# Moving the HGRN lower bounds from VectorE to GpSimd, and one diagonal to a later round

## The chip, the cores and the metric

One of the eight cores of a Trainium2 chip runs the whole program. The time is that of the device in microseconds, and the kernel before is given as the median of 3 runs. The engines are named as the profile names them: PE is TensorE, PEld its weight loads, DVE is VectorE, ACT is ScalarE, POOL is GpSimd and SP is SyncE, which issues most of the DMAs.

## The reference

Two layers of a hybrid backbone run over 128 context tokens and 128 latent tokens (`g` = 0 and 1) that share the weights; everything is float32. A layer first mixes tokens in three branches and then runs a mixture of 16 experts. Two of the three branches matter here. Branch C (HGRN2) needs a lower bound for its forget gates:

```python
lb_cum = jnp.cumsum(jax.nn.softmax(hgrn_lb_logits, axis=1), axis=1)   # (2 directions, DEPTH=2, 512)
lb_all = lb_cum - lb_cum[:, :1]
...
f_f = lb_l[0] + (1.0 - lb_l[0]) * jax.nn.sigmoid(cf_f)
f_b = lb_l[1] + (1.0 - lb_l[1]) * jax.nn.sigmoid(cf_b)
```

So for layer 0 the bound is zero and for layer 1 it is the second share of a softmax over two values. Branch A (mLSTM) needs, for each head, decay matrices and their row maxima:

```python
b = jnp.cumsum(fc, axis=-1)
dmat = jnp.where(causal, b[..., :, None] - b[..., None, :] + ic[..., None, :], -jnp.inf)
m_t = jnp.maximum(b + m[..., None], jnp.max(dmat, -1))
```

## The kernel before, in words

The token mixing of a layer is written as one loop over 72 quarters. The input projection has 18 chunks `c` of 512 columns; a chunk has four quarters, two for each token group `g`, and a quarter is 4 of the 8 partial products of one projection (`q = 4c + 2g + part`, L904). Each engine has its own program that walks the same 72 quarters. Into the quarters the branches are woven as rounds: `H_ROUNDS` (branch C) and `T_ROUNDS` (branches A and B). `plan` gives each round a quarter, and `in_order` issues the rounds of a quarter ahead of its projection work.

Before PE runs its part of round n it waits until ACT, DVE and POOL have each counted round n-1 (`t_act`, `t_dve`, `t_pool`; `h_...` for branch C). An engine with nothing to do in a round adds one to its count.

The rounds the change touches, with their quarters (the same in both layers and both kernels):

- q = 6 `gates`, q = 7 `forget`, q = 8 `cumsum` of branch A. After the last, POOL builds `diagonal(ig, 0)`: two 128x512 products of the identity with the columns of `ig`, written to `dg`. PE multiplies them with ones in the round `max`, g = 0, at q = 10 (L794).
- The lower bounds, at `LB_AT` = 8: the logits lie in `lb_e` (two directions by two layers by 512 columns). At q = 8 DVE takes their maximum into `lb_m` (L1544) and subtracts it (L1546, twice), at q = 9 ACT takes Exp (L1224), at q = 10 DVE adds (L1550), at q = 11 ACT takes Ln and Exp (L1227, L1228), at q = 12 DVE multiplies and scales (L1553, L1554) into `lb`. The round `silu`, g = 0, at q = 13 reads `lb` on DVE (L1391).
- `state` (q = 28) and `norm_state` (q = 30): PE reads other contents of `dg`. On POOL the round `norm_state` then builds `diagonal(ig, 1)` (L1786).
- `gate`, g = 0, at q = 33: ACT and DVE make a sigmoid and DVE multiplies it in (L1504). `max`, g = 1, at q = 34: PE reads `diagonal(ig, 1)` (L794). POOL and DVE also run `level` rounds of branch C here, one a quarter (L344, L1778).

SP issues the load of the logits in layer 0 at 36.66 us and in layer 1 at 756.56 us of the profiled execution.

Of the kernel before, what the change touches and what calls it, by code (L numbers as in the profile page):

```python
# [179 lines left out]
LB_AT = 8  # L180
H_AT = plan(H_ROUNDS, 0, h_needs)
T_AT = plan(T_ROUNDS, 6, t_needs)
assert max(H_AT + T_AT) < TURN_AT and T_AT[0] <= LB_AT and LB_AT + 4 < H_AT[H_ROUNDS.index(("silu", 0, 0))]

assert all(ready_quarter(12 + j, 0) - 1 > (H_AT[-3] if j < 4 else T_AT[T_ROUNDS.index(("gate", 1, 0))]) for j in range(6))

# [2 lines left out]
def build(nc, dram, out):  # L189
    ctx = ExitStack()  # L190
    with ctx:
# [200 lines left out]
        exp_c = sem("exp_c")  # L392
        lb_max = sem("lb_max")
        lb_exp = sem("lb_exp")
        lb_sum = sem("lb_sum")
        rows_added = sem("rows_added")
        cols_filled = sem("cols_filled")
        x_ready = sem("x_ready")
# [683 lines left out]
        def _(act):  # L1082
# [15 lines left out]
            for l in range(DEPTH):  # L1098
# [118 lines left out]
                for q in range(QUARTERS):  # L1217
                    if q == TURN_AT + 2:
                        branch_out(0)
                        branch_out(1)  # L1220
                        sum_rows()
                    if q == LB_AT + 1:
                        act.wait_ge(lb_max, l + 1)
                        act.activation(lb_e, lb_e, ACT.Exp).then_inc(lb_exp, 1)  # L1224
                    if q == LB_AT + 3:
                        act.wait_ge(lb_sum, l + 1)
                        link(act.activation(lb_m, lb_m, ACT.Ln))  # L1227
                        act.activation(lb_m, lb_m, ACT.Exp, scale=-1.0).then_inc(lb_exp, 1)  # L1228
                    in_order(h_round, t_round, q)
                    c, g = q // 4, (q // 2) % 2  # L1230
                    if q in (4 * BK + 3, 4 * BV + 3):

                        which = "na_k" if c == BK else "na_v"
                        act.wait_ge(proj_read, proj(l, c, 0))
                        act.dma_start(out[which][l].rearrange("h t n -> t h n"),
                                      ch[:, 0, c, :].rearrange("p (h n) -> p h n", h=NAH)).then_inc(kv_stored, 16)
                    if q % 2 and c >= 12:

                        act.wait_ge(proj_read, proj(l, c, g))
                        v = ch[:, g, GATE_BUF[c - 12], :]  # L1240
                        act.activation(sig, v, ACT.Exp, scale=-1.0).then_inc(sig_exp, 1)  # L1241
                        act.wait_ge(sig_plus, l * 12 + ((c - 12) * 2 + g + 1))
                        link(act.activation(sig, sig, ACT.Ln))
                        link(act.activation(v, sig, ACT.Exp, scale=-1.0))
# [77 lines left out]
        def _(dve):  # L1322
# [16 lines left out]
            for l in range(DEPTH):  # L1339
# [41 lines left out]
                def h_round(n):  # L1381
                    kind, g, i = H_ROUNDS[n]
                    dve.wait_ge(h_pe, l * NH + (n + 1))
                    if kind == "prep":
# [2 lines left out]
                        ts(hsig, hsig, 1.0, LN_MAX, ALU.add, ALU.min).then_inc(h_plus, 1)  # L1387
                        dve.sem_inc(h_dve, 1)
                    elif kind == "silu":
                        dve.wait_ge(h_exp, l * (3 * G) + (2 * g + 2))  # L1390
                        link(stt(out=h_tmp, in0=h_sig, scalar=1.0, in1=lb[:, :, :], op0=ALU.subtract, op1=ALU.mult))  # L1391
                        stt(out=ch[:, g, CF_F:CF_B + 1, :], in0=h_sig, scalar=TINY, in1=h_tmp, op0=ALU.max, op1=ALU.subtract)
# [143 lines left out]
                for q in range(QUARTERS):  # L1536
                    if q == T_AT[0]:
                        dve.wait_ge(ldata_loaded, l * 16 + 16)
                    in_order(h_round, t_round, q)
                    if q == LB_AT:  # L1540

                        assert DEPTH == 2
                        dve.wait_ge(lb_loaded, l * 16 + 16)
                        link(tt(lb_m, lb_e[:, :, 0, :], lb_e[:, :, 1, :], ALU.max))  # L1544
                        for j in range(DEPTH):
                            ins = tt(lb_e[:, :, j, :], lb_e[:, :, j, :], lb_m, ALU.subtract)  # L1546
                        ins.then_inc(lb_max, 1)
                    if q == LB_AT + 2:
                        dve.wait_ge(lb_exp, l * 2 + 1)
                        tt(lb_m, lb_e[:, :, 0, :], lb_e[:, :, 1, :], ALU.add).then_inc(lb_sum, 1)  # L1550
                    if q == LB_AT + 4:
                        dve.wait_ge(lb_exp, l * 2 + 2)
                        link(tt(lb_m, lb_m, lb_e[:, :, 1, :], ALU.mult))  # L1553
                        link(ts(lb[:, :, :], lb_m, l_("past")[:, 1:2], None, ALU.mult))  # L1554
                    c, g = q // 4, (q // 2) % 2
                    if q % 2:
                        if g:
# [198 lines left out]
        def _(pool):  # L1756
            tt = pool.tensor_tensor
            pool.wait_ge(const_loaded, 16)
            for l in range(DEPTH):
# [29 lines left out]
                def t_round(n):  # L1789
                    kind, g, i = T_ROUNDS[n]  # L1790
                    pool.wait_ge(t_pe, l * NT + (n + 1))
                    if kind == "cumsum":

                        pool.wait_ge(t_dve, l * NT + (n + 1))
                        diagonal(ig, 0).then_inc(t_pool, 1)
                    elif kind == "norm_state":

                        diagonal(ig, 1).then_inc(t_pool, 1)
                    elif kind == "max":
                        pool.wait_ge(t_dve, l * NT + (n + 1))  # L1800
                        tt(mt[:, :, g, :], bc[:, :, g, :], mx[:, :, g, :], ALU.add)
# [25 lines left out]
                    else:  # L1827
                        pool.sem_inc(t_pool, 1)

                for q in range(QUARTERS):  # L1830
                    in_order(h_round, t_round, q)
                    c, g = q // 4, (q // 2) % 2
                    if q % 2 and c >= 12:

                        pool.wait_ge(sig_exp, l * 12 + ((c - 12) * 2 + g + 1))
                        pool.sem_inc(pool_tick, 1)
                        pool.tensor_scalar(sig, sig, 1.0, LN_MAX, ALU.add, ALU.min).then_inc(sig_plus, 1)  # L1837
# [148 lines left out]
```

## Time and profile before

| | |
|---|---|
| median of 3 runs | 1497.89 us (1495.55 to 1498.15) |
| the profiled execution's own time | 1497.89 us |
| its span | 1496.0 us |
| mean granted TensorE clock | 0.984 of full speed |
| busy share: PE, DVE, ACT, POOL | 94%, 40%, 17%, 10% |
| DMA | 379.80 MB, mean 254 GB/s |

The span runs from the first to the last instruction of the profiled execution; 1.9 us of its time lie outside. An engine's busy time counts its instructions from start to end. In a row of the timeline the first number is the start in us from the span's start, the second how long the merged row lasts, and the brackets at its end give how long the engine was idle before it and what released it. Idle time of an engine that nobody waits for costs nothing.

### The profile page before, as it was taken

What the parts mean: (1) busy time and instruction counts of PE and PEld (TensorE: products, weight loads), DVE (VectorE), ACT (ScalarE), POOL (GpSimd) and SP (SyncE); (2) the same over time, 40 slices, a digit from 0 to 9 for tenths busy, and PEclk for the clock granted to TensorE, in tenths of its full rate; (3) what the DMA queues carried; (4) which work ended last, traced back from release to release, by engine and by line L of the source; (5) the groups of instructions that cost most, each with busy time, mean ns of one, the idle gap of its engine ahead of it and who ended that gap; (6) DMA issues with size and microseconds to landing.
All of it is one profiled execution on the core that took longest, in us unless ns stands there. A gap on an engine that the chain in (4) does not pass through costs nothing. (4 is left out here: it accounts for less than half of the span.)

```text
span 1496.0 us, 17330 instructions
## 1 busy us (share of the span) xinstructions
PE 1399.9 (94%) x6534; PEld 688.3 (46%) x6534; DVE 598.1 (40%) x1110; ACT 251.2 (17%) x468; POOL 151.0 (10%) x130
## 2 busy tenths in 40 slices
PE   5999989999999899999989999999999989999994
PEld 2445445444445444444434554544444544444441
DVE  1353444331135444334454443443213444434435
ACT  0131220222201111111113121112230111111110
POOL 0113160112100000000001313301120000000000
PEclk9899999999999999999999999999999999999997
DMA  9754545635523999999774444544345099999992
GB/s 383 295 229 164 199 161 190 242 129 234 229 111 123 386 379 390 389 370 391 321 299 189 189 149 153 190 186 172 137 168 233 2 364 385 392 376 387 385 395 93
DMA packets 40255, 379.80 MB, mean 254 GB/s; under 512 B 7946, under 2 KB 12170, under 8 KB 17292
## 3 DMA queue, kind: packets, MB, share of 16 engines
q1 hardware_dynamic: 31776, 375.83, 63.2%
q10 hardware_dynamic: 8428, 3.29, 0.8%
q8 instruction: 33, 0.54, 0.1%
q14 instruction: 18, 0.15, 0.0%
HBM read 374.76 MB, written 4.33 MB: 253 GB/s over the span
## 5 line engine op out<-in xcount | busy, mean ns | idle before, releaser
L904 PE MATMUL psum<-ring,hT 128*128 128x512 f32 x1152 | 522.9, 603 | 12.4 <-DVE rows L1571 6.6
L904 PEld LDWEIGHTS psum<-ring,hT 128*128 128x128 f32 x1152 | 214.7, 193 | 255.5 <-issue 247.4
L1015 PE MATMUL psum<-ring,tbuf 128*64 128x256 f32 x2048 | 234.8, 382 | 4.8 <-DVE tbuf L1691 4.8
L1015 PEld LDWEIGHTS psum<-ring,tbuf 128*64 128x64 f32 x2048 | 144.9, 138 | 111.0 <-issue 41.2
L1042 PE MATMUL psum<-ring,tbuf 128*64 128x512 f32 x512 | 116.9, 598 | 0.9 <-ACT tbuf L1295 0.9
L1565 DVE TENSOR_TENSOR ch<-psum,bias_ring 128x512 f32<-128x512 f32 x68 | 46.8, 689 | 167.9 <-PE psum L904 167.9
L1697 DVE TENSOR_SCALAR tbuf<-tbuf 128x256 f32<-128x256 f32 x32 | 9.4, 294 | 213.1 <-ACT tbuf L1285 213.1
L1718 DVE TENSOR_TENSOR ch<-ch,psum 128x512 f32<-128x512 f32 x128 | 79.4, 682 | 17.1 <-PE psum L1053 13.1
L928 PE MATMUL psum<-ring,tbuf 128*128 128x512 f32 x192 | 82.9, 593 | 0.0
L1837 POOL TENSOR_SCALAR ldata<-ldata 128x512 f32<-128x512 f32 x24 | 46.1, 1920 | 284.5 <-ACT ldata L1241 284.5
L1786 POOL TENSOR_TENSOR tbuf<-const,sm 128x512 f32<-128x512 f32 x16 | 20.4, 1293 | 493.8 <-DVE sm L1447 466.9
L1053 PE MATMUL psum<-tbuf 64*128 64x512 f32 x256 | 63.6, 615 | 1.6 <-ACTq L522 1.6
L1001 PE MATMUL psum<-ch,tbuf 128*64 128x512 f32 x256 | 62.0, 605 | 2.4 <-DVE tbuf L1678 2.3
L1042 PEld LDWEIGHTS psum<-ring,tbuf 128*64 128x64 f32 x512 | 33.9, 136 | 61.3 <-issue 59.9
L928 PEld LDWEIGHTS psum<-ring,tbuf 128*128 128x128 f32 x192 | 36.3, 190 | 45.1 <-issue 45.0
L942 PE MATMUL psum<-ring,hT 128*128 128x512 f32 x128 | 55.8, 594 | 1.4 <-ACT hT L1251 1.4
L1698 DVE RECIPROCAL tbuf<-tbuf 128x256 f32<-128x256 f32 x32 | 56.1, 1753 | 1.1
L344 POOL TENSOR_TENSOR hbuf<-hbuf 128x512 f32<-128x512 f32 x28 | 44.4, 1587 | 78.2 <-PE psum L750 78.2
L1691 DVE COPY tbuf<-psum 128x512 f32<-128x512 f32 x32 | 22.1, 691 | 74.9 <-PE psum L676 74.9
L344 DVE TENSOR_TENSOR hbuf<-hbuf 128x512 f32<-128x512 f32 x28 | 21.5, 768 | 60.5 <-PE psum L750 60.5
L750 PEld LDWEIGHTS psum<-hbuf 128*128 128x128 f32 x256 | 34.0, 191 | 24.7 <-issue 13.8
L1291 ACT ACTIVATE tbuf<-psum 128x256 f32<-128x256 f32 x32 | 12.3, 384 | 180.9 <-PE psum L1026 180.9
(268 smaller groups left out, 1219.4 us busy)
## 6 DMA issues: line engine op xcount, KB each, us to landing
ring<-in_stream SPq DMA_DIRECT2D x162, 2048.0 KB, 9.6
bias_ring<-in_b_in SPq DMA_DIRECT2D x36, 256.0 KB, 8.1
ldata<-in_ldata SPq DMA_DIRECT2D x2, 2329.0 KB, 24.0
ch<-in_stream SPq DMA_DIRECT2D x2, 2048.0 KB, 25.2
hbuf<-in_ln SPq DMA_DIRECT2D x4, 1024.0 KB, 7.3
hbuf<-row_mem SPq DMA_DIRECT2D x4, 1024.0 KB, 6.4
hbuf<-in_stream SPq DMA_DIRECT2D x1, 2048.0 KB, 8.2
tbuf<-in_stream SPq DMA_DIRECT2D x1, 2048.0 KB, 11.5
```

Of the source, the lines that this page charges most:

```text
L344: return engine.tensor_tensor(v, v, other.unsqueeze(3).to_broadcast([P, 2, W // (2 * half), half]), ALU.mult)
L904: mm = pe.matmul(bank(PJ + g), hT[:, k, g * P:(g + 1) * P], w[:, k, :], start=(k == 0), stop=(k == KT - 1))
L928: mm = pe.matmul(bank(BR_BANK[g] + hf), brT[:, b % 2, k, g * P:(g + 1) * P], w[:, k, hf * W:(hf + 1) * W], start=(k == 0), stop=(k == BT - 1))
L942: mm = pe.matmul(bank(2 * hf + g), hT[:, k, g * P:(g + 1) * P], w[:, k, :], start=(k == 0), stop=(k == KT - 1))
L1001: mm = pe.matmul(psum[halves_of[hf], 2, :], e_pick[:, g, :], h2tok[:, g, hf * W:(hf + 1) * W], start=(g == 0), stop=(g == 1))
L1015: mm = pe.matmul(psum[halves_of[hf], j, 0:FE // 2], xgT[:, k, :], w_up(j)[:, k, hf * (FE // 2):(hf + 1) * (FE // 2)], start=(k == 0), stop ...
L1042: mm = pe.matmul(psum[halves_of[hf], 5, :], ehidT[:, (k % 2) * P + (k // 2) * CAP:(k % 2) * P + (k // 2) * CAP + CAP], w_down[:, k, hf * W ...
L1053: pe.matmul(bank(SPREAD[g][hf]), e_selT[halves_of[hf], g, :], e_out[halves_of[hf], :], start=True, stop=True)\
L1565: ins = tt(ch[:, g, c if c < 12 else GATE_BUF[c - 12], :], bank(PJ + g), bias_ring[:, c % RING, :], ALU.add)
L1698: mlink(dve.reciprocal(esig, esig))
L1718: tt(yh, yh, bank(SPREAD[g][hf]), ALU.add).then_inc(spread_added, 1)
L1837: pool.tensor_scalar(sig, sig, 1.0, LN_MAX, ALU.add, ALU.min).then_inc(sig_plus, 1)
```

## The change

The lower bounds leave their five places in DVE's and ACT's loops. DVE keeps the maximum alone and takes it at the start of q = 8, ahead of the round `cumsum`. The subtractions, the sum, the product and the scaling are issued by POOL, in one function `lower_bounds` that POOL runs at q = 8 ahead of the rounds of that quarter; ACT runs its three activations in one stretch at q = 8, also ahead of that quarter's rounds. A new semaphore `lb_top` hands the maximum to POOL, and `lb_ready` hands `lb` to DVE's `silu`. POOL now builds a diagonal in whatever round stands just before a `max`: for g = 0 that is `cumsum` as before, for g = 1 it is `gate` of g = 0 in place of `norm_state`, with a wait on DVE's count of that round.

```diff
@@ ACT @@
-                    if q == LB_AT + 1:
+                    if q == LB_AT:
                         act.wait_ge(lb_max, l + 1)
                         act.activation(lb_e, lb_e, ACT.Exp).then_inc(lb_exp, 1)
-                    if q == LB_AT + 3:
                         act.wait_ge(lb_sum, l + 1)
                         link(act.activation(lb_m, lb_m, ACT.Ln))
                         act.activation(lb_m, lb_m, ACT.Exp, scale=-1.0).then_inc(lb_exp, 1)
@@ DVE @@
                     elif kind == "silu":
+                        if g == 0:
+                            dve.wait_ge(lb_ready, l + 1)
...
+                    if q == LB_AT:
+
+                        dve.wait_ge(lb_loaded, l * 16 + 16)
+                        tt(lb_m, lb_e[:, :, 0, :], lb_e[:, :, 1, :], ALU.max).then_inc(lb_top, 1)
                     in_order(h_round, t_round, q)
-                    if q == LB_AT:
-
-                        assert DEPTH == 2
-                        dve.wait_ge(lb_loaded, l * 16 + 16)
-                        link(tt(lb_m, lb_e[:, :, 0, :], lb_e[:, :, 1, :], ALU.max))
-                        for j in range(DEPTH):
-                            ins = tt(lb_e[:, :, j, :], lb_e[:, :, j, :], lb_m, ALU.subtract)
-                        ins.then_inc(lb_max, 1)
-                    if q == LB_AT + 2:
-                        dve.wait_ge(lb_exp, l * 2 + 1)
-                        tt(lb_m, lb_e[:, :, 0, :], lb_e[:, :, 1, :], ALU.add).then_inc(lb_sum, 1)
-                    if q == LB_AT + 4:
-                        dve.wait_ge(lb_exp, l * 2 + 2)
-                        link(tt(lb_m, lb_m, lb_e[:, :, 1, :], ALU.mult))
-                        link(ts(lb[:, :, :], lb_m, l_("past")[:, 1:2], None, ALU.mult))
@@ POOL @@
-                    if kind == "cumsum":
+                    nxt = T_ROUNDS[n + 1] if n + 1 < NT else None
+                    if nxt and nxt[0] == "max":
 
                         pool.wait_ge(t_dve, l * NT + (n + 1))
-                        diagonal(ig, 0).then_inc(t_pool, 1)
-                    elif kind == "norm_state":
-
-                        diagonal(ig, 1).then_inc(t_pool, 1)
+                        diagonal(ig, nxt[1]).then_inc(t_pool, 1)
...
+                def lower_bounds():
+
+                    assert DEPTH == 2
+                    pool.wait_ge(lb_top, l + 1)
+                    for j in range(DEPTH):
+                        ins = tt(lb_e[:, :, j, :], lb_e[:, :, j, :], lb_m, ALU.subtract)
+                    ins.then_inc(lb_max, 1)
+                    pool.wait_ge(lb_exp, l * 2 + 1)
+                    tt(lb_m, lb_e[:, :, 0, :], lb_e[:, :, 1, :], ALU.add).then_inc(lb_sum, 1)
+                    pool.wait_ge(lb_exp, l * 2 + 2)
+                    link(tt(lb_m, lb_m, lb_e[:, :, 1, :], ALU.mult), pool_tick)
+                    link(pool.tensor_scalar(lb[:, :, :], lb_m, l_("past")[:, 1:2], None, ALU.mult), lb_ready)
+
                 for q in range(QUARTERS):
+                    if q == LB_AT:
+                        lower_bounds()
                     in_order(h_round, t_round, q)
```

What stands in a row on POOL at the start of layer 0, before. The two L1786 pairs are the diagonals of `ig` and of `mx` for g = 0, L1801 and L1802 belong to the round `max`:

```order
L1786 ISA [waits t_pe,const_loaded,ldata_loaded]
L1786 TENSOR_TENSOR tbuf<-const,sm 128x512 [waits t_dve,t_pe]
L1786 TENSOR_TENSOR tbuf<-const,sm 128x512
L1801 TENSOR_TENSOR sm<-sm 128x2x4 [waits h_pe,t_dve,t_pe]
L1802 TENSOR_TENSOR sm<-ldata,sm 128x2x4
L1786 TENSOR_TENSOR tbuf<-const,sm 128x512 x2
```

And the same place on POOL in the changed kernel, where L1825 to L1831 are the lower bounds and L1778 is the diagonal:

```order
L1825 ISA [waits t_pe,const_loaded,ldata_loaded]
L1825 TENSOR_TENSOR ch<-ch 128x2x512 [waits lb_top]
L1825 TENSOR_TENSOR ch<-ch 128x2x512
L1828 TENSOR_TENSOR ch<-ch 128x1024 [waits lb_exp]
L1830 TENSOR_TENSOR ch<-ch 128x1024 [waits lb_exp]
L1831 TENSOR_SCALAR lb<-ch,ldata 128x1024 [waits pool_chain]
L1778 TENSOR_TENSOR tbuf<-const,sm 128x512 [waits pool_chain,t_dve,t_pe]
L1778 TENSOR_TENSOR tbuf<-const,sm 128x512
L1791 TENSOR_TENSOR sm<-sm 128x2x4 [waits h_pe,t_dve,t_pe]
```

Five wide instructions, two of which wait for ACT, now stand ahead of the first diagonal.

On POOL around the rounds `norm_state` to `max` of g = 1, layer 0, before. The first L1786 pair is `diagonal(ig, 1)`, L1768 to L1778 are branch C's rounds `turn` and `level`:

```order
L1786 TENSOR_TENSOR tbuf<-const,sm 128x512 [waits t_pe,h_pe]
L1786 TENSOR_TENSOR tbuf<-const,sm 128x512
L1768 TENSOR_TENSOR hbuf<-hbuf 128x512 [waits h_act,h_pe]
L344 TENSOR_TENSOR hbuf<-hbuf 128x512 [waits h_pe,hgrn_stored]
L1778 TENSOR_TENSOR hbuf<-hbuf 128x512
L344 TENSOR_TENSOR hbuf<-hbuf 128x256x2 [waits t_pe,h_pe]
L1778 TENSOR_TENSOR hbuf<-hbuf 128x256
L1801 TENSOR_TENSOR sm<-sm 128x2x4 [waits t_dve,t_pe]
```

The same place in the changed kernel, with the line numbers of the changed file (L1760 is L1768 of before, L1770 is L1778, L1778 is L1786, L1791 is L1801):

```order
L1760 TENSOR_TENSOR hbuf<-hbuf 128x512 [waits t_pe,h_pe,h_act]
L344 TENSOR_TENSOR hbuf<-hbuf 128x512 [waits h_pe]
L1770 TENSOR_TENSOR hbuf<-hbuf 128x512
L1778 TENSOR_TENSOR tbuf<-const,sm 128x512 [waits t_dve,t_pe]
L1778 TENSOR_TENSOR tbuf<-const,sm 128x512
L344 TENSOR_TENSOR hbuf<-hbuf 128x256x2 [waits h_pe]
L1770 TENSOR_TENSOR hbuf<-hbuf 128x256
L1791 TENSOR_TENSOR sm<-sm 128x2x4 [waits t_dve,t_pe]
```

The diagonal has moved past `turn` and the first wide `level`, waits for DVE's count of `gate`, and stands ahead of the next `level`.

## Rows read from the trace of the kernel before

**Rows 1.** the page's first part: busy us (share of the span) and instructions

```profile
PE 1399.9 (94%) x6534; PEld 688.3 (46%) x6534; DVE 598.1 (40%) x1110; ACT 251.2 (17%) x468; POOL 151.0 (10%) x130
```

**Rows 2.** PE's timeline, layer 0 (start us, us, engine line op)

```profile
66.38 7.11 PE L904 MATMUL psum<-ring,hT 128*128 128x512 f32 x16
73.33 1.88 PE L794 MATMUL psum<-tbuf,const 128*128 128x512 f32 x4
```

**Rows 3.** PE by line, 73 to 185 us (busy us, mean ns, idle before)

```profile
L904 PE MATMUL psum<-ring,hT 128*128 128x512 f32 x178 | 79.8, 594 | 0.0
...
L807 PE MATMUL psum<-values,tbuf 128*128 128x129 f32 x16 | 2.2, 279 | 0.9 <-DVE values L1563 0.9
```

**Rows 4.** POOL's timeline, layer 0

```profile
67.35 3.85 POOL L1786 TENSOR_TENSOR tbuf<-const,sm 128x512 f32<-128x512 f32 x2 [66.92 <-DVE sm L1447]
...
81.14 2.03 POOL L1786 TENSOR_TENSOR tbuf<-const,sm 128x512 f32<-128x512 f32 x2
```

**Rows 5.** DVE's timeline, layer 0

```profile
66.21 0.69 DVE L1565 TENSOR_TENSOR ch<-psum,bias_ring 128x512 f32<-128x512 f32 x1 [1.15 <-PE psum L904]
66.82 0.17 DVE L1446 COPY sm<-psum 128x16 f32<-128x16 f32 x1
...
67.11 1.22 DVE L1544 TENSOR_TENSOR ch<-ch 128x1024 f32<-128x1024 f32 x1
68.36 3.92 DVE L1546 TENSOR_TENSOR ch<-ch 128x1024 f32<-128x1024 f32 x2
```

**Rows 6.** ACT's timeline, layer 0

```profile
72.32 1.91 ACT L1224 ACTIVATE ch<-ch 128x2048 f32<-128x2048 f32 x1 [7.53 <-DVE ch L1546]
...
81.00 1.06 ACT L1227 ACTIVATE ch<-ch 128x1024 f32<-128x1024 f32 x1 [1.10 <-DVE ch L1550]
82.08 1.06 ACT L1228 ACTIVATE ch<-ch 128x1024 f32<-128x1024 f32 x1
```

**Rows 7.** POOL by line and shape, whole run (busy us, mean ns, idle before)

```profile
L1837 POOL TENSOR_SCALAR ldata<-ldata 128x512 f32<-128x512 f32 x24 | 46.1, 1920 | 284.5 <-ACT ldata L1241 284.5
...
L1816 POOL TENSOR_TENSOR ch<-tbuf 128x512 f32<-128x512 f32 x4 | 5.1, 1266 | 0.3
...
L1802 POOL TENSOR_TENSOR sm<-ldata,sm 128x8 f32<-128x8 f32 x4 | 0.8, 199 | 0.0
```

**Rows 8.** PE's timeline, 20 to 50 us, before and after an idle stretch

```profile
22.75 7.13 PE L904 MATMUL psum<-ring,hT 128*128 128x512 f32 x16 [0.22 <-DVE hT L1359]
...
41.59 8.78 PE L904 MATMUL psum<-ring,hT 128*128 128x512 f32 x15 [2.19 <-ACT hT L1094]
```

**Rows 9.** granted clock by stretch (the column PEclk)

```profile
42.00:46.00 4.00, 4.00 (x6) 1.52 (x6) 0.00 (x0) 0.00 (x0) 0.00 (x0) 0.52 0.95 403
46.00:50.00 4.00, 4.00 (x11) 1.82 (x10) 0.69 (x1) 0.00 (x0) 0.00 (x0) 1.00 1.03 436
...
197.00:200.00 3.00, 2.49 (x6) 1.25 (x7) 2.75 (x5) 0.63 (x1) 0.88 (x1) 1.00 0.00 0
```

**Rows 10.** PE's timeline around `max`, g = 1, layer 0

```profile
197.51 1.95 PE L794 MATMUL psum<-tbuf,const 128*128 128x512 f32 x4 [2.02 <-issue]
199.30 3.60 PE L904 MATMUL psum<-ring,hT 128*128 128x512 f32 x8
```

**Rows 11.** DVE's timeline at the same place

```profile
196.34 1.07 DVE L1504 TENSOR_TENSOR ch<-tbuf 128x512 f32<-128x512 f32 x1 [1.36 <-ACT tbuf L1193]
```

**Rows 12.** POOL's timeline at the same place

```profile
175.01 2.04 POOL L1786 TENSOR_TENSOR tbuf<-const,sm 128x512 f32<-128x512 f32 x2 [13.44 <-PE psum L819]
...
195.57 1.28 POOL L344 TENSOR_TENSOR hbuf<-hbuf 128x512 f32<-128x512 f32 x1 [1.43 <-PE psum L750]
```

**Rows 13.** PE's timeline around `max`, g = 1, layer 1

```profile
925.27 2.60 PE L794 MATMUL psum<-tbuf,const 128*128 128x512 f32 x4 [2.02 <-issue]
927.66 4.69 PE L904 MATMUL psum<-ring,hT 128*128 128x512 f32 x8
```

**Rows 14.** PE's timeline, layer 1, `max` of g = 0

```profile
804.63 1.88 PE L794 MATMUL psum<-tbuf,const 128*128 128x512 f32 x4
```

More of the change, by code:

```diff
@@ L182 @@
 T_AT = plan(T_ROUNDS, 6, t_needs)
-assert max(H_AT + T_AT) < TURN_AT and T_AT[0] <= LB_AT and LB_AT + 4 < H_AT[H_ROUNDS.index(("silu", 0, 0))]
+assert max(H_AT + T_AT) < TURN_AT and T_AT[0] <= LB_AT < H_AT[0]
 assert all(ready_quarter(12 + j, 0) - 1 > (H_AT[-3] if j < 4 else T_AT[T_ROUNDS.index(("gate", 1, 0))]) for j in range(6))
@@ L394, in build @@
         lb_exp = sem("lb_exp")
+        lb_top = sem("lb_top")
         lb_sum = sem("lb_sum")
+        lb_ready = sem("lb_ready")
         rows_added = sem("rows_added")
```

## The prediction

> **What bounds the kernel now.** I read the page's first part, then PE's timeline in the stretch of the change, then the rows of that stretch for POOL, DVE and ACT, and last PE around the other place that the diff names. PE is busy for 1399.9 of 1496.0 us, DVE for 598.1 and POOL for 151.0 [rows 1], so the question in every place is whether PE waits there. It does not at the lower bounds: the sixteen projection products that start at 66.38 run until 73.5, and the product of `max`, g = 0, starts at 73.33, in the tail of the last of them [rows 2]. From 73 to 185 us the 178 projection products wait for nothing, and of the branch products one waits 0.9 us [rows 3]. So PE has no idle time there that a lighter DVE could give back, and a wait put in front of it would be paid in full.
>
> What PE needs at 73.33 is POOL's diagonal. POOL has it from 67.35 to 71.20 [rows 4]. PE's slack is therefore 73.33 - 71.20 = 2.1 us, and that is all the room the change has. ACT is idle for 7.5 us before its Exp [rows 6].
>
> **Part 1, the lower bounds ahead of the diagonal (q = 8).** POOL now issues two subtractions, the sum, the product and the scaling before the diagonal, and stands still while ACT takes Exp and then Ln and Exp. All of it is in series. Nothing of it lies beside other work on POOL, and behind it queue first the diagonal, for which PE waits at q = 10, and then everything on PE.
>
> Start: DVE can take the maximum when the projection's addition is through; the copy that had that place starts at 66.82, and the maximum takes 1.22 [rows 5], so it is done at 68.04. A hand-over from DVE to POOL costs 0.15 (DVE's `ig` is ready at 67.02 + 0.18 = 67.20, POOL starts at 67.35 [rows 4]; the 0.18 is the length of L1447, the row between those shown). POOL starts at 68.2.
>
> A wide instruction on POOL: the trace has no elementwise row of 1024 columns there. At 512 contiguous columns a TENSOR_TENSOR takes 1.266 us, at 8 columns 0.199 [rows 7]. That is 2.1 ns a column, and 2.35 at 1024; twice the 512 row is 2.53. I take 2.45. The bounds are 2.03, the time of two uncontended diagonal halves of 512 columns, and 3.85, the same two while DVE worked beside them [rows 4]. The scaling is a TENSOR_SCALAR with one operation; the row with two operations at 512 columns takes 1.92 [rows 7], so at 1024 it is 3.84 if the operations cost nothing apart and 1.92 if they cost half each. I take 2.9, the middle, since no row is nearer to one end.
>
> The Trainium skill (GPSIMD Engine Reference, 3.1 Elementwise) gives 4497 ns for an add of 2048 float32 columns. Halved that is 2.25, and the sum with it would be about 1.5 us less for the whole kernel; the 1.266 of this trace is above that rate, and I stay with the trace.
>
> The chain from 68.2: two subtractions 4.9; hand-over 0.1 and ACT's Exp 1.91 [rows 6]; hand-over 0.15 and the sum 2.45; hand-over 0.1 and Ln and Exp 2.14 (81.00 to 83.14 [rows 6]); hand-over 0.15 and the product 2.45; its own wait 0.05 and the scaling 2.9; its own wait 0.05 and the diagonal 2.03 [rows 4]; hand-over to PE 0.1. Together 19.5, so PE starts `max` at 87.7 in place of 73.33: **14.4 us** of waiting. In layer 1 the product starts at 804.63 [rows 14], 731.30 later, with the same instructions ahead of it, and nothing in the chain depends on the layer: again 14.4. The logits' load has landed in both layers (13 to 14 us after issues at 36.7 and 756.6, against 66.8 and 798.1), so taking the maximum ahead of `cumsum` adds no wait. `cumsum` itself is now 1.2 us later on DVE, which is covered by the chain on POOL. With the bounds of the wide instructions the wait is 11.8 (four at 2.03, the scaling at 1.92) to 22.7 (four at 3.85, the scaling at 3.84, the diagonal at 3.85).
>
> **What DVE sheds** is the subtraction pair of 3.92 [rows 5] and three shorter instructions a layer. I cost that at nothing: PE has no wait on DVE there [rows 3]. ACT's work is the same in amount; its three activations and `prep` behind them are through at about 86, before PE goes on.
>
> **The clock after the wait.** After an idle stretch PE ran slow here: fifteen products from 41.59 took 8.78 us where sixteen took 7.13 from 22.75 [rows 8], and the granted clock was 0.52 (the lower of the two levels, 1.2 GHz) from 42 to 46 us and 1.00 from 46 [rows 9]. Fifteen at the full rate are 6.68, so this cost 2.1 us. A 14 us wait is longer than the one before that row. I take 2.1 for each layer, with bounds of 0 (the clock is kept) and 4.2 (twice as long a slow stretch).
>
> **Part 2, `diagonal(ig, 1)` in the round `gate`.** Before, POOL built it at 175.01 [rows 12], 22 us ahead of its use. PE's `max`, g = 1, starts at 197.51 after 2.02 us of idleness [rows 10], just behind DVE's product of `gate`, which ends at 197.41 [rows 11]: that product is what PE waits for. Now the diagonal starts behind this very product: hand-over 0.15, 2.04 for the pair, hand-over 0.1, so PE starts at 199.7, **2.2 us** later. POOL's `level` work, which ran from 195.57 [rows 12], waits behind the diagonal too, but the next PE round that needs it comes a quarter later (3.60 of projection [rows 10]) and POOL's 2.3 us for it fit. Bounds: 2.0 and 4.0 (a contended pair, 3.85). Layer 1 has the same idleness of 2.02 [rows 13]: again 2.2. There the clock fell at this wait: the same products took 2.60 and 4.69 instead of 1.95 and 3.60 [rows 10, 13], 1.7 us, while layer 0 kept it (1.00 [rows 9]). With a wait of 4.2 us I expect the fall in layer 0 too: 1.7, with bounds of 0 and 2.1; in layer 1 it is already in the time.
>
> **Sum.** 2 x 14.4 + 2 x 2.1 + 2 x 2.2 + 1.7 = 39.1 us on the profiled execution's own 1497.89 us, which is also the median: **1537 us**, slower by 2.6%. With every term at its bound it is 1525.5 and 1562. A measurement of this kernel can tell about 0.2% (3 us) from no change.
>
> **The rivals.**
>
> *The clock is kept* through the waits. For it: layer 0 kept it through 2.02 us of idleness [rows 9]. Against it: an idle time of 2.19 beside a slow stretch [rows 8] and the fall of layer 1 [rows 13]. Time: 1497.9 + 28.8 + 4.4 = 1531.
>
> *POOL and DVE slow each other all along.* The first diagonal took 3.85 beside DVE's subtractions and 2.03 alone at 81.14 [rows 4]. If every wide POOL instruction of the chain ran at that rate, each layer would lose 4 x 1.4 + 1.8 = 7.4 more, and 1.8 at `gate`: 1537 + 18.4 = 1555. Against it: in the chain DVE has only one addition that reads PSUM and one scaling of `prep`, since it waits for PE otherwise. The Trainium skill (GPSIMD Engine Reference, 8. Key points) says the two engines share SBUF interfaces and contend when DVE reads two SBUF inputs; by that rule the chain would run uncontended here, as I have it.
>
> *The other side: DVE was the bound, and PE gains.* If PE's pace up to the round `silu` (q = 13) were set by DVE, shedding at least 3.92 a layer [rows 5] would give 1490. The place that decides is q = 10: POOL would have to have chain and diagonal ready by 73.33, that is in 5.1 us from 68.2. The two subtractions alone take 4.9, or 4.1 at the lower bound. Against it also stands that PE waits for nothing there [rows 3].
>
> *Part of the wait is given back later*, where PE waits for a transfer that goes on meanwhile. The ring has three slots, each loaded when PE frees it, and PE does not wait for them in this stretch [rows 3]; the waits of 2.02 at `gate` hang on work that PE itself starts. If both were given back, 1533; if more, down to 1520.
>
> **Chances.** The forecast 0.77, the clock kept 0.10, the contended POOL 0.06, something given back 0.04, the other side 0.03. The range runs from 1528 to 1549: below it lie the other side, a large return and the lowest ends of POOL's rates; above it the contended case. Faster by over 0.2% 0.02, within 0.2% 0.02 (the other side with a gain too small to see), slower by over 0.2% 0.96.
>
> **What the changed profile would show.** On PE, an idle time of about 14 us ahead of `max`, g = 0, in both layers, ended by POOL's second diagonal half. On POOL, four TENSOR_TENSOR of about 2.45 and a TENSOR_SCALAR between 1.9 and 3.8 in front of it. The granted clock near 0.5 for some 4 us after it. At `max`, g = 1, 4.2 us of idleness, ended by POOL and no longer by DVE. Equal stretches elsewhere, the experts above all. The forecast is wrong if `max`, g = 0, starts within 5 us of its old place, if POOL's instructions lie outside 2.0 to 3.9, or if a later stretch is shorter than before.

## The result, and the profile after

The changed kernel takes 1540.78 us (median of 4 runs, 1537.88 to 1541.80), the kernel before, run beside it, 1498.02 us. The ratio is 1.0286, with an interval of 1.0270 to 1.0303: slower by 42.8 us. The profiled execution took 1537.58 us with a span of 1535.8, which is 39.8 more than the span of before. The page's first part, which answers to [rows 1]:

```profile
PE 1406.4 (92%) x6534; PEld 693.7 (45%) x6534; DVE 591.1 (38%) x1100; ACT 250.9 (16%) x468; POOL 170.9 (11%) x140
```

POOL has ten instructions and 19.9 us more, DVE ten instructions and 7.0 us less. PE has as many instructions as before and 6.5 us more busy time: the same work takes longer on it. The windows further down show that a part of the loss is clock and not idleness.

**The first place, `max` of g = 0.** POOL's timeline after, layer 0 (start, length, engine, line, operation; in brackets the idle time before it and its releaser; L1825 to L1831 are the lower bounds, L1778 the diagonal):

```profile
66.62 4.65 POOL L1825 TENSOR_TENSOR ch<-ch 128x1024 f32<-128x1024 f32 x2 [66.18 <-DVE ch L1545]
73.29 2.34 POOL L1828 TENSOR_TENSOR ch<-ch 128x1024 f32<-128x1024 f32 x1 [2.02 <-ACT ch L1226]
77.88 2.34 POOL L1830 TENSOR_TENSOR ch<-ch 128x1024 f32<-128x1024 f32 x1 [2.25 <-ACT ch L1229]
80.45 3.31 POOL L1831 TENSOR_SCALAR lb<-ch,ldata 128x1024 f32<-128x1024 f32 x1 [0.23 <-POOL ch L1830]
84.01 2.04 POOL L1778 TENSOR_TENSOR tbuf<-const,sm 128x512 f32<-128x512 f32 x2 [0.25 <-POOL lb L1831]
```

And PE's timeline after, the rows that answer to [rows 2] and [rows 14], layer 0 and then layer 1:

```profile
64.87 7.11 PE L906 MATMUL psum<-ring,hT 128*128 128x512 f32 x16
86.19 3.36 PE L796 MATMUL psum<-tbuf,const 128*128 128x512 f32 x4 [14.21 <-POOL tbuf L1778]
89.39 7.03 PE L906 MATMUL psum<-ring,hT 128*128 128x512 f32 x16
...
819.48 7.11 PE L906 MATMUL psum<-ring,hT 128*128 128x512 f32 x16
840.80 3.75 PE L796 MATMUL psum<-tbuf,const 128*128 128x512 f32 x4 [14.21 <-POOL tbuf L1778]
844.35 8.25 PE L906 MATMUL psum<-ring,hT 128*128 128x512 f32 x16
852.52 1.92 PE L695 MATMUL psum<-ring,scZ 128*32 128x512 f32 x16
```

Read the two together. POOL's rows follow one another from 66.62 to 86.05 with gaps that only ACT's activations and two waits of POOL on itself leave, and PE starts 0.14 us behind the last. From the projection's start to the product of `max` it took 73.33 - 66.38 = 6.95 us before, and takes 86.19 - 64.87 = 21.32 after, in both layers: 14.37 us a layer.

**The second place, `max` of g = 1.** PE's timeline after, layer 0 and then layer 1, answering to [rows 10] and [rows 13]:

```profile
208.67 1.17 PE L752 MATMUL psum<-hbuf 128*128 128x128 f32 x8
214.16 3.75 PE L796 MATMUL psum<-tbuf,const 128*128 128x512 f32 x4 [4.31 <-POOL tbuf L1778]
217.70 4.11 PE L906 MATMUL psum<-ring,hT 128*128 128x512 f32 x8
...
961.29 1.17 PE L752 MATMUL psum<-hbuf 128*128 128x128 f32 x8
966.78 3.38 PE L796 MATMUL psum<-tbuf,const 128*128 128x512 f32 x4 [4.32 <-POOL tbuf L1778]
970.00 3.60 PE L906 MATMUL psum<-ring,hT 128*128 128x512 f32 x8
```

The wait of 2.02 has become one of 4.3, and its releaser is now POOL. **The clock** behind both places in layer 0, from the windows of the changed kernel (stretch, its length, then PE, PEld, DVE, ACT and POOL busy, granted clock, share and GB/s of the DMAs):

```profile
72.00:86.00 14.00, 0.00 (x0) 0.00 (x0) 2.45 (x2) 7.66 (x6) 9.98 (x5) 0.62 0.02 7
86.00:90.00 4.00, 3.81 (x6) 1.81 (x7) 0.41 (x1) 0.00 (x0) 0.04 (x1) 0.62 0.02 4
90.00:97.00 7.00, 7.00 (x23) 2.76 (x26) 3.06 (x6) 0.00 (x0) 2.36 (x4) 1.00 0.00 0
...
214.00:218.00 4.00, 3.84 (x5) 1.81 (x6) 0.05 (x1) 0.63 (x1) 1.83 (x3) 0.50 0.00 0
218.00:222.00 4.00, 4.00 (x12) 1.81 (x12) 2.87 (x5) 0.00 (x0) 0.85 (x3) 0.91 0.00 0
```

And behind the first place in layer 1:

```profile
841.00:845.00 4.00, 4.00 (x5) 1.62 (x6) 0.41 (x1) 0.00 (x0) 0.00 (x0) 0.50 0.00 0
845.00:849.00 4.00, 4.00 (x9) 1.63 (x8) 2.51 (x5) 0.00 (x0) 1.20 (x3) 0.78 0.00 0
```

The clock falls while PE stands idle, and PE's first work afterwards runs at the lower level (0.50, 1.2 GHz) before the clock is back at 1.00 (2.4 GHz). How long it stays low differs. A mean of 0.62 over 4 us is 3 us at 0.50 and 1 at 1.00. Read like that, it is low until about 89.0 at the first place in layer 0, 2.8 us behind the start of `max`; until about 846.8 in layer 1, 5.9 us behind it; and until about 218.7 at the second place in layer 0, 4.6 us behind it.

### The profile page after: what moved, and what is told of

It reads as the page before. It is cut to its first block and busy times, and to the rows that moved or that the text cites. A ratio compares the mean times of both kernels' runs of the same rounds, so it can differ in the third digit from the quotient of the medians.

```text
span 1535.8 us, 17336 instructions
## 1 busy us (share of the span) xinstructions
PE 1406.4 (92%) x6534; PEld 693.7 (45%) x6534; DVE 591.1 (38%) x1100; ACT 250.9 (16%) x468; POOL 170.9 (11%) x140
## 5 line engine op out<-in xcount | busy, mean ns | idle before, releaser
L1825 POOL TENSOR_TENSOR ch<-ch 128x1024 f32<-128x1024 f32 x4 | 9.3, 2349 | 470.4 <-DVE ch L1545 470.4
L796 PE MATMUL psum<-tbuf,const 128*128 128x512 f32 x32 | 22.0, 825 | 37.0 <-POOL tbuf L1778 37.0
```

## The experiments

Ten kernels ran. Each is compared with the kernel before on the same chip.

**The two parts, one at a time.** The first is the changed kernel with the second part undone:

```diff
-                    nxt = T_ROUNDS[n + 1] if n + 1 < NT else None
-                    if nxt and nxt[0] == "max":
+                    if kind == "cumsum":
                         pool.wait_ge(t_dve, l * NT + (n + 1))
-                        diagonal(ig, nxt[1]).then_inc(t_pool, 1)
+                        diagonal(ig, 0).then_inc(t_pool, 1)
+                    elif kind == "norm_state":
+                        diagonal(ig, 1).then_inc(t_pool, 1)
```

> The changed kernel with diagonal(ig, 1) back in the round norm_state; the lower bounds stay in one block on POOL. My theory: the wait of 14.4 us a layer at max, g = 0, and the slow clock behind it stay, and the two waits at max, g = 1, fall back from 4.3 to 2.0 us, with 2 us of slow clock in layer 0: 1533 to 1536 us. Rival, that the move of the diagonal costs nothing and all of the loss is the bounds: 1541.

Measured: 1532.17 us (1530.51 to 1537.16) against 1498.88, ratio 1.0238 (1.0211 to 1.0266), a little below the range that I had expected. The wait at `max`, g = 1, is back at 2.02 in layer 0, and the product behind it runs at the full rate:

```profile
213.09 1.95 PE L796 MATMUL psum<-tbuf,const 128*128 128x512 f32 x4 [2.02 <-issue]
```

The second is the kernel before with the same edit the other way round, the second part alone:

> The kernel before with diagonal(ig, 1) moved to the round gate and nothing else. My theory: 2.3 us more of waiting a layer and some 2 us of slow clock in layer 0: 1503 to 1505 us, and with e1's part it adds up to the whole. Rival, that the diagonal is covered: 1498.

Measured: 1504.60 (1503.76 to 1506.82), ratio 1.0038 (1.0023 to 1.0053). PE's timeline of the second, layer 0:

```profile
199.96 3.46 PE L794 MATMUL psum<-tbuf,const 128*128 128x512 f32 x4 [4.32 <-POOL tbuf L1786]
```

The same wait of 4.3 as in the full change, with the lower bounds untouched. The parts cost 33.3 and 5.7 us, 39.0 together, against 42.8 for both; the intervals of the two differences (about 4 and 2 us either way) cover the rest, so the parts add up.

**Is it the diagonal's place on POOL alone?** The changed kernel with POOL's block behind the rounds of q = 8; ACT's block stays ahead of them:

```diff
 for q in range(QUARTERS):
-                    if q == LB_AT:
-                        lower_bounds()
                     in_order(h_round, t_round, q)
+                    if q == LB_AT:
+                        lower_bounds()
```

> The changed kernel, but POOL issues the rounds of q = 8 (with the first diagonal) ahead of the block of the lower bounds; ACT still runs its three activations ahead of its rounds of q = 8. Theory A, two engines hold PE: the diagonal is ready at about 70, but PE waits for ACT's count, which comes behind Ln and Exp at about 81: the wait falls from 14.4 to about 7.7 us a layer, 1526 to 1529 us. Theory B, POOL's order alone holds PE: no wait at q = 10 is left, 1504 to 1510 us.

Measured: 1526.35 (1523.41 to 1527.36), ratio 1.0184 (1.0160 to 1.0208). The diagonal, the activation and PE's product of this kernel, from the timelines of POOL, ACT and PE:

```profile
66.61 2.04 POOL L1778 TENSOR_TENSOR tbuf<-const,sm 128x512 f32<-128x512 f32 x2 [66.18 <-DVE sm L1450]
...
78.73 1.06 ACT L1229 ACTIVATE ch<-ch 128x1024 f32<-128x1024 f32 x1
...
78.81 3.78 PE L796 MATMUL psum<-tbuf,const 128*128 128x512 f32 x4 [7.19 <-ACTq L1204]
```

The diagonal is there at 68.65, and PE still waits until 78.81, for ACT. ACT only counts the round `cumsum`, but in its program that count stands behind the block, and PE starts 0.08 us after ACT's last activation does. Two engines were in PE's way, and taking one out gives back half of the wait.

**Both out of the way.** The same kernel with ACT's block also behind the rounds:

```diff
+                    in_order(h_round, t_round, q)
                     if q == LB_AT:
                         act.wait_ge(lb_max, l + 1)
                         ...
-                    in_order(h_round, t_round, q)
```

> The changed kernel with the block of lower bounds behind the rounds of q = 8 on both POOL and ACT. Neither the diagonal nor ACT's count then waits for the block. My theory: max, g = 0, is on time, but the block still holds POOL (to about 86) and ACT's prep (to about 85), so POOL's part of max and its second diagonal come at 89 and PE waits about 7 us at decay, g = 0, instead: 1520 to 1526 us. Rival, that the order at q = 8 is the whole cause: 1504 to 1508 us, which is the moved diagonal(ig, 1) alone.

Measured: 1525.61 (1524.04 to 1525.82) against 1500.36, ratio 1.0169 (1.0153 to 1.0186). PE's timeline, layer 0:

```profile
72.61 1.88 PE L796 MATMUL psum<-tbuf,const 128*128 128x512 f32 x4
...
89.85 3.75 PE L796 MATMUL psum<-tbuf,const 128*128 128x512 f32 x4 [6.65 <-POOL tbuf L1778]
```

and the first of the three POOL instructions that end in that product's diagonal:

```profile
87.35 0.20 POOL L1791 TENSOR_TENSOR sm<-sm 128x8 f32<-128x8 f32 x1 [0.41 <-DVE sm L1456]
```

`max` starts on time, and the wait moves to the next product that needs a diagonal, that of `mx`. POOL builds it at 87.67; before, it was begun at 81.14 [rows 4]. Again two engines hold it at nearly the same time. POOL is through with the scaling at 86.95 (83.64 + 3.31), and then waits 0.41 for DVE. DVE's work on `max` ends at 87.20, because it stands behind the scaling of `prep` (82.43 to 84.22), and that waits for `prep` on ACT, behind ACT's block. Whether the block stands ahead of the rounds or behind them, 17 us in one piece (66.62 to 83.76 in the changed kernel), on engines that walk their rounds in order, is longer than the distance between two rounds of branch A.

**The work on POOL, but in pieces.** POOL's three pieces stand behind the rounds of q = 8, 10 and 12, ACT's two at q = 9 and 11 as before, and `diagonal(ig, 1)` stays in `norm_state`:

```diff
                     in_order(h_round, t_round, q)
+                    if q in (LB_AT, LB_AT + 2, LB_AT + 4):
+                        lower_bounds((q - LB_AT) // 2)
```

> The lower bounds on POOL as in the changed kernel, but in three pieces behind the rounds of q = 8, 10 and 12, with ACT's activations back at q = 9 and 11; diagonal(ig, 1) in norm_state. My theory: the same work on the slower engine costs nearly nothing when no diagonal stands behind it; ACT's prep comes 1 to 2 us later, which may cost 0 to 1 us a layer: 1498 to 1501 us. Rival, that wide work on POOL costs by itself (contention with DVE, longer level rounds): over 1505. Rival on the other side, that the 7 us which DVE sheds a layer are worth something: under 1495.

Measured: 1500.96 (1498.75 to 1506.52, ten runs), ratio 1.0024 (1.0010 to 1.0039). PE's timeline, layer 0, then DVE's row of `silu`:

```profile
71.27 1.88 PE L796 MATMUL psum<-tbuf,const 128*128 128x512 f32 x4
...
83.09 1.95 PE L796 MATMUL psum<-tbuf,const 128*128 128x512 f32 x4 [1.22 <-POOL tbuf L1779]
...
96.27 1.50 PE L678 MATMUL psum<-const,ch 128*128 128x128 f32 x12 [0.93 <-issue]
...
93.08 1.23 DVE L1395 SCALAR_TENSOR_TENSOR hbuf<-hbuf,lb 128x1024 f32<-128x1024 f32 x1 [6.58 <-POOLq L477]
```

and POOL's row of the scaling:

```profile
90.08 2.85 POOL L1836 TENSOR_SCALAR lb<-ch,ldata 128x1024 f32<-128x1024 f32 x1 [0.23 <-POOL ch L1835]
```

All five wide instructions run on POOL, and DVE sheds the same ten instructions as in the changed kernel. The loss is 1.5 to 5.8 us by the interval, in place of 33. What is left are two short waits a layer: at 83.09 for the diagonal of `mx`, and at 96.27 behind `silu`, which DVE can only start at 93.08, when POOL has scaled `lb` (90.08 + 2.85). The first hangs on ACT: its Exp runs when POOL has subtracted, and `prep` of branch C stands behind it, so that DVE scales `prep` 5.23 us after `max` starts and not 2.57, and branch A's work of `max` stands behind that on DVE. So the work on POOL costs little and its place nearly everything; and the relief of DVE gained nothing that can be measured, since the ratio is above 1 and not below.

**The place, without the engine.** The same block at the same place, but on DVE, with `diagonal(ig, 1)` in `norm_state`:

```diff
                     if q == LB_AT:
                         dve.wait_ge(lb_loaded, l * 16 + 16)
-                        tt(lb_m, lb_e[:, :, 0, :], lb_e[:, :, 1, :], ALU.max).then_inc(lb_top, 1)
+                        link(tt(lb_m, lb_e[:, :, 0, :], lb_e[:, :, 1, :], ALU.max))
+                        ...
+                        link(ts(lb[:, :, :], lb_m, l_("past")[:, 1:2], None, ALU.mult))
                     in_order(h_round, t_round, q)
```

> The same block of lower bounds ahead of cumsum, with the same waits for ACT, but all its elementwise work on DVE; diagonal(ig, 1) in norm_state. It separates place from engine. My theory: the block takes 11.7 us from 66.8, then cumsum and the diagonal: max, g = 0, is 7.8 us late in place of 14.4, and the clock falls all the same (1.5 to 3 us a layer): 1516 to 1520 us, so that of the bounds' loss a bit more than half is the place and the rest the slower engine. Rival, that the engine is the whole cause: 1500 or less.

Measured: 1514.06 (1512.65 to 1518.74) against 1498.20, ratio 1.0109 (1.0074 to 1.0144). PE's and DVE's timelines, layer 0:

```profile
78.71 3.75 PE L796 MATMUL psum<-tbuf,const 128*128 128x512 f32 x4 [7.12 <-POOL tbuf L1784]
...
73.94 1.22 DVE L1550 TENSOR_TENSOR ch<-ch 128x1024 f32<-128x1024 f32 x1 [2.21 <-ACT ch L1229]
75.20 0.75 DVE L1551 TENSOR_SCALAR lb<-ch,ldata 128x1024 f32<-128x1024 f32 x1
```

Now `cumsum` on DVE, and with it the diagonal, stands behind the block, and PE waits 7.1 us. The time is below the 1516 to 1520 that I had expected: `max` is 7.3 us late (14.23 from the projection's start, 6.95 before) and not 7.8. Of the 14.2 us of waiting in the changed kernel, half is the place alone and half the slower engine in it. The times agree: 15.9 us here against 33.3 with the block on POOL.

The Trainium skill (GPSIMD Engine Reference, 4.1 Engine selection) calls GpSimd about half as fast on elementwise work with two inputs and "roughly line-rate" with one. The first agrees: 2.34 us on POOL for the instruction that takes 1.22 here on DVE. The second doesn't: the scaling reads one tensor and takes 2.85 on POOL while DVE is idle (the spread version), against 0.75 on DVE, 3.8 times as long. The measurement decides.

**The clock's share.** The changed kernel with sixteen products that nobody reads, written to a free bank, on PE ahead of `max`, g = 0, to keep it busy in the wait:

```diff
+                    if (kind, g) == ("max", 0):
+                        for _ in range(16):
+                            pe.matmul(bank(5), ident, const[:, 0:W], start=True, stop=True)
```

> The changed kernel with 16 dummy products of 128x512 on PE ahead of its wait at max, g = 0, in both layers (0.87 us each, 13.9 us, so that they end before the wait does). My theory: the wait's length stays, the granted clock stays at 1.00 behind it, and the 1.5 and 3.0 us of slow products of the two layers come back: 1535 to 1538 us. Rival, that the slow stretch behind a wait is not the clock's: 1541, or more if the dummies overrun.

Measured: 1535.12 (1533.46 to 1536.20), ratio 1.0252 (1.0216 to 1.0289). PE's timeline, layer 0, and the window that answers to the second one of after:

```profile
72.98 13.90 PE L779 MATMUL psum<-const 128*128 128x512 f32 x32
87.36 1.95 PE L799 MATMUL psum<-tbuf,const 128*128 128x512 f32 x4 [0.49 <-POOL tbuf L1781]
...
86.00:90.00 4.00, 3.51 (x9) 1.29 (x8) 0.65 (x1) 0.00 (x0) 1.22 (x2) 1.00 0.00 0
```

The product of `max` starts 21.33 us after the projection, as late as in the changed kernel, but takes 1.95 in both layers and not 3.36 and 3.75. With the projection behind it, it takes 8.75 in both layers (87.36 to 96.11, 837.76 to 846.51), against 10.16 and 11.72 in the changed kernel: 4.4 us back. By the medians the kernel is 5.7 us faster than the changed one. The intervals of the two ratios overlap, so the rows show this and the times only agree with it.

**Is the wait at `gate` the next limit?** `SPARE` is the planner's table of spare quarters left behind a round. In the kernel before and in the changed one I gave `gate` of g = 0 one, so that every later round of branches A and B comes a quarter later:

```diff
-SPARE = {..., ("decay", 1): 1, "na_scores": 1}
+SPARE = {..., ("decay", 1): 1, ("gate", 0): 1, "na_scores": 1}
```

> The kernel before with one spare quarter behind the round gate, g = 0 (so max, g = 1, and all later rounds of branches A and B come one quarter later). My theory: the 2.0 us wait for gate's product in each layer goes, and with it the slow clock of layer 1 (1.7): 1491 to 1494 us. Rival, that the later rounds meet other waits one quarter on and give it back: 1498.

Measured: 1496.44 (1491.61 to 1496.96, ten runs) against 1498.20, ratio 0.9984 (0.9968 to 1.0000): above the 1491 to 1494 of my theory, and nearer to the rival. The two waits of 2.02 are gone, but PE's timeline shows new ones further down, three of 1.20 in layer 0, of which two are:

```profile
306.41 0.66 PE L676 MATMUL psum<-const,ldata 128*128 128x128 f32 x4 [1.20 <-ACT tbuf L1195]
...
326.91 0.43 PE L841 MATMUL psum<-ch,tbuf 128*128 128x64 f32 x2 [1.20 <-ACT tbuf L1200]
```

The spare quarter moved every later round of these branches against branch C and the projection, and they give back most of what `gate` gained. For the changed kernel:

> The changed kernel with the same spare quarter. My theory: the moved diagonal is then hidden behind the quarter's projection: both waits of 4.3 us go, with 2 us of slow clock in each layer: 1528 to 1531 us. Rival, that the moved diagonal costs through POOL's later level rounds and not through max: 1536 or more.

Measured: 1538.74 (1533.66 to 1544.58), ratio 1.0266 (1.0217 to 1.0314), nothing gained that the interval can tell, and my theory missed. The four executions lie in two pairs, 1533.7 and 1534.0, 1543.5 and 1544.6. The trace is of the slowest one and does not show what parts them. The timelines of POOL, ACT and PE, layer 0:

```profile
214.39 2.48 POOL L1778 TENSOR_TENSOR tbuf<-const,sm 128x512 f32<-128x512 f32 x2 [3.04 <-DVE ch L1507]
216.83 1.28 POOL L344 TENSOR_TENSOR hbuf<-hbuf 128x512 f32<-128x512 f32 x1
...
218.21 0.63 ACT L1127 ACTIVATE hbuf<-hbuf 128x512 f32<-128x512 f32 x1 [4.70 <-POOL hbuf L344]
...
218.89 2.08 PE L752 MATMUL psum<-hbuf 128*128 128x128 f32 x8 [2.76 <-ACT hbuf L1127]
```

`max` no longer waits. In its place the next `level` round of branch C does: its POOL instruction stands behind the diagonal, ACT waits for that, and PE for ACT. The diagonal in `gate` is late for both of its neighbours.

**A version that beats both.** The kernel before, with `gate` a quarter earlier and everything behind it where it was; PE's order of instructions is that of before:

```diff
-SPARE = {..., "norm_state": 2, ...}
+SPARE = {..., "norm_state": 1, ("gate", 0): 1, ...}
```

> The kernel before with the round gate, g = 0, one quarter earlier (q = 32 in place of 33: norm_state keeps one spare quarter instead of two and gate gets one), so that max, g = 1, and all later rounds stay where they are. Theory A: the 2.0 us wait for gate's product goes in both layers and nothing else moves, and with it the slow clock that followed it: 1491 to 1494 us. Rival, from the kernel with max a quarter later (1496): something else waits instead, such as a level round behind the changed order on ACT or DVE: 1496 or more.

Measured: 1493.43 (1491.91 to 1494.95, six runs) against 1500.36, ratio 0.9958 (0.9945 to 0.9971). PE's timeline, layer 0 and then layer 1:

```profile
195.08 1.88 PE L794 MATMUL psum<-tbuf,const 128*128 128x512 f32 x4
...
921.36 1.88 PE L794 MATMUL psum<-tbuf,const 128*128 128x512 f32 x4
```

No wait stands ahead of `max`, where it was 2.02 before in both layers [rows 10, 13], and in layer 1 the slow clock behind it is gone as well. From the `level` products a quarter ahead of `max` to those behind it PE takes 10.91 in both layers (189.32 to 200.23, 915.60 to 926.51), against 13.17 and 14.86 before (189.56 to 202.73, 917.33 to 932.19): 2.3 and 3.9 us less, 6.2 together. The ratio says 6.3. The spans of the profiled executions differ by 4.3 only (1496.0 and 1491.7), since this one is slower elsewhere, above all at the start of the experts (last section). The place that the second part of the change touched did have 2 us a layer to give; they lay in the quarter of `gate`, not in that of the diagonal.

## Why the prediction was right, and where it was not

The forecast was 1537 us (1528 to 1549); measured were 1540.78. The range also holds the 1531 of the rival in which the clock is kept, so the time alone would not have told the two apart; the windows of the granted clock do. The mechanism is shown: undoing a part removes its wait, and spreading the block removes nearly all of the first one. Its terms, each as the difference of starts of rows on PE, for both layers in us:

| term | forecast | measured |
|---|---|---|
| wait at `max`, g = 0 | 28.8 | 14.37 + 14.37 = 28.7 |
| clock behind it | 4.2 | 1.49 + 3.04 = 4.5 |
| wait at `max`, g = 1 | 4.4 | 2.30 + 2.30 = 4.6 |
| clock behind it | 1.7 | 2.27 - 0.27 = 2.0 |
| sum | 39.1 | 39.9 |

The waits at g = 1 are counted from the start of the `level` products to that of `max`: 5.49 (208.67 to 214.16, 961.29 to 966.78) against 3.19 before in both layers. The clock terms compare the product of `max` and the projection behind it, start to start, with the same two before. At g = 0 they are 10.16 (86.19 to 96.35, where the next branch product starts) against 8.67 in layer 0 and 11.72 (840.80 to 852.52) against 8.68 in layer 1; at g = 1 7.49 (214.16 to 221.65) against 5.22, and 6.65 (966.78 to 973.43) against 6.92.

- **The wait of 14.4.** The sum was right to 0.03, but that is luck, since several of its numbers were off. The wide TENSOR_TENSOR took 2.34 to 2.35 and not 2.45 (four: 0.5 too much); the slope between the rows of 512 and 8 columns [rows 7] had given 2.35, and I should have stayed with it. The scaling took 3.31 and not 2.9 (0.4 too little): 2.9 is what it takes undisturbed (2.85 in the spread version), and the rest is DVE's doing (below). POOL's two waits on itself were 0.23 and 0.25 and not 0.05 (0.4 too little). The four hand-overs between POOL and ACT were 0.03 to 0.08 and not 0.1 to 0.15 (0.3 too much). These errors cancelled. The 2.25 us that the prediction got by halving the time of an add of 2048 columns is too low because a part of the time does not grow with the columns: the two rows of 8 and 512 columns, carried on to 2048, give 4.52 us, an estimate, which agrees with the 4497 ns that the Trainium skill (GPSIMD Engine Reference, 3.1 Elementwise) states.
- **The wait at `gate`.** 2.3 against 2.2, again by two errors that cancelled. The pair took 2.48 and not 2.04, with DVE's `level` product beside it (1.22 long, 0.68 before). And DVE's product of `gate` took 0.69 where it had taken 1.07 beside POOL's `level` work [rows 11, 12], so the diagonal could start 0.4 earlier. The reason why `level` on POOL would cost nothing ("fit in the quarter") was wrong as a property of the place: it held because `max` itself was late. Once `max` was on time, 2.76 us appeared there (the run with the spare quarter).
- **The clock, this step failed in its single values.** Behind the same wait of 14.21 it cost 1.49 in layer 0 and 3.04 in layer 1, where I had 2.1 for each. Each is about half of the time that the clock stayed low (2.8 and 5.9 us), and I had taken that time from one row. At `max`, g = 1, layer 0 lost 2.27, above my upper bound of 2.1, and layer 1 gained 0.27, where I had nothing. The sum of the four, 6.5, lay near the 5.9 forecast.
- **DVE's relief at nothing.** Shown by the spread version, which is not faster (1.0024). The rival in which DVE was the bound is out.
- **POOL and DVE slow each other.** Not all along: the four wide TENSOR_TENSOR ran at 2.34 to 2.35. But the one scaling of `prep` on DVE that the prediction named (79.28 to 81.04) reached into POOL's scaling (from 80.45), which took 3.31 in place of 2.85: 0.46 us of waiting a layer that I had at nothing. It takes 3.31 too with POOL's block, or both blocks, behind the rounds, where DVE's scaling reaches 0.6 us into it as well. So the chain did not run uncontended, as the prediction's sentence on the two SBUF inputs had it. That sentence is half of the rule: the Trainium skill (GPSIMD Engine Reference, 8. Key points) names DVE instructions in a 2-port perf mode beside those with two SBUF inputs. `prep`'s scaling reads one tensor, and no run shows in which mode it ran.
- **Given back later.** Nothing was. But the stretches that the change does not touch were not equal, where I had forecast that they would be. Between the places (96.35 to 208.67 and 852.52 to 961.29 in the changed kernel) PE takes as long as before to 0.01 us. Ahead of the first place it is 1.51 us faster (projection at 64.87, not 66.38). From the second place to the first of layer 1 it is 2.88 slower (221.65 to 819.48 against 202.73 to 797.68), and at the end 1.44 faster (from 973.43 against from 932.19). By the prediction's own sign, a later stretch that is shorter, the last speaks against it; the rows put it down to the clock behind a wait that both kernels have (last section). That the spans differ by 39.8, almost the sum of the terms, is luck: the three differences cancel to 0.07.
- **The 3 us between 1537.6 and the median.** Of the executions of the changed kernel two, the profiled one among them, took 1537.6 and 1537.9 us at a mean clock of 0.975; four took 1540.4 to 1541.8 at 0.969 to 0.972. Slow stretches of 1.5 to 3 us that come and go at places that the change does not touch (the point above) would explain it. No trace of such an execution exists, so where they lie stays open.

## What to carry to other kernels

When an idle engine takes over a chain, what counts is which counts and operands stand behind the chain in that engine's own program, and who needs them next: 2.1 us of slack stood against 17 us of chain. Look at every engine that takes part, also at one that only counts a round, and put the chain in pieces behind the rounds of several quarters. Before you move an operand next to its use, read what ends the wait there: here it was DVE's product, so the gain lay in the round of that product and not in the operand.

## What the runs showed of the hardware that I had not expected

POOL slows DVE as well, down to the smallest instruction. DVE's timeline after, layer 0:

```profile
66.65 2.35 DVE L1450 TENSOR_TENSOR sm<-sm 128x16 f32<-128x16 f32 x1
...
79.28 1.76 DVE L1388 TENSOR_SCALAR hbuf<-hbuf 128x1536 f32<-128x1536 f32 x1 [6.57 <-ACT hbuf L1111]
```

The first has 16 columns and took 0.18 before. It starts 0.03 us behind POOL's first subtraction and ends with it: 69.00 against the start of the second at 68.9. With POOL's subtractions later (the spread version) the same instruction takes 0.17. The second took 0.96 before and overlaps POOL's product of 77.88 to 80.22, behind which it ends 0.82 later. The Trainium skill (Trainium Architecture — The Big Picture, What this means for kernel authors) describes the port pair of these two engines as an exclusive lock and not a shared bandwidth; the first row agrees with that.

PE's clock after a wait is not a fixed price. 2.02 us of idleness left it at the higher level in layer 0 and not in layer 1 [rows 9, 13]. The kernels with this wait (before, the first part alone, the spread version, the block on DVE) have eight of it: behind four of them the product of `max` took 1.95, behind the other four 2.60 to 3.58. Five kernels have the wait of 4.3 us (the changed one, the second part alone, the two with blocks behind the rounds, the one with the unread products), and behind all ten the product took 3.38 to 3.75. The same 14.2 us cost 1.5 us in one layer and 3.0 in the other. A forecast should carry it as a range of some 1.5 to 3 us for each long wait.

It is not fixed between executions either, at a place that the change does not touch. At the start of the experts PE waits 2.4 us in both kernels and then runs the same 64 products, in layer 0 and layer 1 before, and in layer 0 and layer 1 after:

```profile
491.55 7.13 PE L1015 MATMUL psum<-ring,tbuf 128*64 128x256 f32 x64 [2.40 <-DVE tbuf L1691]
1213.33 8.71 PE L1015 MATMUL psum<-ring,tbuf 128*64 128x256 f32 x64 [2.39 <-DVE tbuf L1691]
...
509.90 9.96 PE L1017 MATMUL psum<-ring,tbuf 128*64 128x256 f32 x64 [2.39 <-DVE tbuf L1683]
1254.50 7.13 PE L1017 MATMUL psum<-ring,tbuf 128*64 128x256 f32 x64 [2.40 <-DVE tbuf L1683]
```

The granted clock was 1.00 from 491 to 495 us before and 0.50 from 509 to 514 after. The difference of 2.83 us in layer 0 is nearly all of the 2.88 by which that stretch of the changed kernel is longer, and the 1.58 in layer 1 covers the 1.44 by which its end is shorter. In the kernel with `gate` a quarter earlier both rows are 10.08. So two single traces of this kernel can differ by some us of clock that no edit made, and a term is best read from the rows of its own place.
